# Half heads swapped by DMA, expert weights unsplit in a ring of 19 places, and a reordered router

**Profile.** How to read it: one execution, slowest core, us unless ns; L and a number is a source line. 1 busy time by engine, 2 the same in 40 slices (tenths; PEclk the granted TensorE clock), 3 DMA queues, 4 the chain that set the end, 5 groups by cost and what they waited for, 6 DMA issues and landing times.

```text
span 2807.6 us, 36515 instructions
## 1 busy us (share of the span) xinstructions
PE 2642.6 (94%) x14834; PEld 1992.0 (71%) x14834; DVE 1647.5 (59%) x2744; ACT 1189.3 (42%) x1815; POOL 138.7 (5%) x101
## 2 busy tenths in 40 slices
PE   6999999999999999999999999999999989989878
PEld 4777677888876786767888887676776758745446
DVE  4698556645446488655645455445435534489767
ACT  3226543423334224653424234345322324388765
POOL 0020000000000020000000000000000000033210
PEclk9999999999999999999999999999999989999999
DMA  3112232232221222233223222312111124599982
GB/s 139 61 64 102 72 124 98 90 104 91 92 89 64 77 74 81 85 109 109 90 90 105 90 91 90 120 55 78 58 49 42 35 95 142 205 382 396 401 335 97
DMA packets 64144, 334.95 MB, mean 119 GB/s; under 512 B 9570, under 2 KB 10338, under 8 KB 31076
## 3 DMA queue, kind: packets, MB, share of 16 engines
q1 hardware_dynamic: 58852, 324.15, 32.0%
q0 software_dynamic: 5120, 8.40, 0.9%
HBM read 312.59 MB, written 28.31 MB: 121 GB/s over the span
## 4 chain that ended last, share of the span: by engine, by line
PE 84%; DVE 7%; ACT 5%; issue 3%; DMA 1%; SPq 0%; POOLq 0%; DVEq 0%; ACTq 0%
PE bank L911 15%; PE bank L913 15%; PE bank L912 15%; PE bank L1091 4%; PE bank L1093 3%; PE bank L1092 3%; PE bank L3212 2%; PE bank L3213 2%; PE bank L3228 2%; PE bank L2310 2%; PE bank L1135 2%; PE bank L1165 1%; PE bank L1155 1%; PE bank L1082 1%; PE bank L2297 1%
## 5 line engine op out<-in xcount | busy, mean ns | idle before, releaser
L911 PE MATMUL bank<-XH,wh 128*128 128x512 f32 x1328 | 530.5, 399 | 13.2 <-DVE XL L1387 8.9
L913 PE MATMUL bank<-XH,wl 128*128 128x512 f32 x1328 | 519.6, 391 | 0.0
L912 PE MATMUL bank<-XL,wh 128*128 128x512 f32 x1328 | 519.5, 391 | 0.0
L1346 DVE TENSOR_TENSOR wl<-raw,wh 128x2048 fp32r<-128x2048 f32 (+1 forms) x165 | 364.0, 2208 | 155.6 <-ACT wh L1878 155.6
L1878 ACT ACTIVATE wh<-raw 128x2048 fp32r<-128x2048 f32 (+1 forms) x165 | 303.4, 1840 | 178.7 <-DMA raw<-in_W 178.6
L911 PEld LDWEIGHTS bank<-XH,wh 128*128 128x128 f32 x1328 | 249.8, 188 | 87.9 <-DVE XL L1387 18.2
L912 PEld LDWEIGHTS bank<-XL,wh 128*128 128x128 f32 x1328 | 250.3, 188 | 53.4 <-issue 3.2
L913 PEld LDWEIGHTS bank<-XH,wl 128*128 128x128 f32 x1328 | 249.9, 188 | 53.9
L911 PE MATMUL bank<-arena_rounded,wh 128*128 128x512 f32 x576 | 230.6, 400 | 5.3 <-DVE arena_rounded L1592 3.2
L912 PE MATMUL bank<-arena_rounded,wh 128*128 128x512 f32 x576 | 229.1, 398 | 0.0
L913 PE MATMUL bank<-arena_rounded,wl 128*128 128x512 f32 x576 | 229.0, 398 | 0.0
(11 more groups left out here) (541 smaller groups left out, 4478.8 us busy)
## 6 DMA issues: line engine op xcount, KB each, us to landing
raw<-in_W SPq DMA_DIRECT2D x153, 1024.0 KB, 4.9
arena<-in_WE SPq DMA_DIRECT2D x40, 1024.0 KB, 25.6
wh_full<-in_WE SPq DMA_DIRECT2D x19, 1024.0 KB, 26.9
raw<-in_WE SPq DMA_DIRECT2D x18, 1024.0 KB, 26.4
gsave<-scr SPq DMA_DIRECT2D x48, 256.0 KB, 2.2
scr<-gsave SPq DMA_DIRECT2D x48, 256.0 KB, 3.8
hT<-in_WE SPq DMA_DIRECT2D x12, 1024.0 KB, 26.3
cst<-in_WE SPq DMA_DIRECT2D x7, 1024.0 KB, 26.9
```

The source lines that it names most:

```text
L911: pe.matmul(ps[0:c.stop - c.start, :], h[:, k, c], hi, start=i == 0, stop=False)
L912: pe.matmul(ps[0:c.stop - c.start, :], h[:, k, c], lo, start=False, stop=False)
L913: mm = pe.matmul(ps[0:c.stop - c.start, :], l[:, k, c], hi, start=False, stop=i == len(xs) - 1)
L1346: w_lo.inc(dve.tensor_tensor(wl[:, i % 3, 0:k], raw[:, i % 3, 0:k], wh[:, i % 3, 0:k].bitcast(F32), ALU.subtract), i)
```

**Starting point.**

- time, median of 3 runs (lowest to highest): 2810.83 us (2810.78 to 2810.89)
- profiled execution: its time, its span: 2809.1 us, 2807.6 us
- mean granted TensorE clock: 0.979
- busy share: PE, DVE, ACT, POOL: 94%, 59%, 42%, 5%
- chain that ended last: PE, DVE, ACT, issue, DMA: 84%, 7%, 5%, 3%, 1%
- of it, the rotation matmul (L1082): 1%
- GB/s in slices 34 to 39 of 40 (70 us each): 142, 205, 382, 396, 401, 335

**Computes.**

```python
def first_block(x, p, ...):
    cos, sin = rope_tables(length, D_A)
    for i in range(DEPTH):                       # DEPTH = 2
        u = rms_norm(h, g_mix_norm[i])
        h = h + token_mixers(u, w_in[i], ..., cos, sin)   # heads normed, scaled, rotated
        ...

def hier_moe(x, w_grp, b_grp, w_exp, b_exp, e_gate, e_up, e_down):
    ...                                          # 2 experts for each of 512 tokens, comb = weights
    for e in range(N_EXPERTS):                   # 32
        h = jax.nn.silu(xt @ e_gate[e]) * (xt @ e_up[e])
        out = out + (h * comb[:, e:e + 1]) @ e_down[e]
```

**Change tried.** The rotation matmul goes away: ScalarE writes the scaled head, SyncE swaps its halves with four DMAs of 32 rows each, GpSimd multiplies by sine and by cosine. `RU` gets a third buffer. The expert gate and up blocks are no longer split; the product is plain float32 with 64 columns on alternating halves, and the splits' homes (XH, XL) become ring places, 19 in all. Three expert blocks are loaded among the branches' loads. In the router, small products move ahead of the products that spread the norm rows.

```diff
@@ first projections, TensorE, VectorE, ScalarE, GpSimd
-                        rotate(li, t)
-            def rotate(li, t):
-                ps = opened(("rot", li, t))
-                pe.wait_ge(*(bank.empty(("win", li, t))))
-                mm = pe.matmul(ps, C("rot"), head_at(t), start=True, stop=True)
-                bank.filled(mm, ("rot", li, t))
...
-                            bank.emptied(dve.tensor_scalar(head_at(s), bank.ap(key), K(f"g{HEADS[s][:2]}{li}", 0), None,
-                                                           ALU.mult), key)
...
-                bank.emptied(dve.tensor_tensor(u, bank.ap(key), C("sin"), ALU.mult), key)
...
+                            bank.emptied(act.activation(head_at(s), bank.ap(key), ACT.Copy, scale=K(f"g{HEADS[s][:2]}{li}", 0)), key)
...
-                    pool.wait_ge(*bank.full(("rot", li, t)))
+                    pool.wait_ge(*halved[t % 3]((li, t, 3)))
+                    pool.tensor_tensor(RU[t % 3], RU[t % 3], C("sin"), ALU.mult)
                     cosd.inc(pool.tensor_tensor(head_at(t), head_at(t), C("cos"), ALU.mult), (li, t))
@@ SyncE
+            def swap_halves(li, t):
+                sync.wait_ge(*bank.empty(("win", li, t)))
+                if t >= 3:
+                    sync.wait_ge(*roped(li, t - 3))
+                src, dst = head_at(t), RU[t % 3]
+                for q in range(4):
+                    a, b = 32 * q, 32 * (q ^ 1)
+                    halved[t % 3].inc(sync.dma_start(dst[a:a + 32, :], src[b:b + 32, :]), (li, t, q))
...
+                load_to(n0 + 2)
+                for s in range(20):
+                    if s == 4:
+                        load_to(n0 + 5)
+                    if s % 2:
+                        load_to(n0 + s // 2 + (3 if s < 4 else 4))
+                    t = s if s < 3 else 3 if s == 4 else s - 3
+                    if s != 3 and 0 <= t < 16 and (s < 5 or t > 3):
+                        swap_halves(li, t)
...
-            gates_back(2, SECOND + 24)
+            static = expert_weights_in(sync, range(NE), lambda i, part_: A["WE"][i, part_])
+            load_to(SECOND + 27)
+            sync.wait_ge(*xab_lo(("b", 3)))
+            next(static)
+            for j in (2, 3):
+                sync.wait_ge(*mixed_o((2, 2 * (j - 2) + 1)))
+                gates_in(2, j)
+                load_to(SECOND + 24 + j + 2)
+                next(static)
@@ router, TensorE
-            for i in range(3):
+            for i in range(2):
                 embed_some(i)
             for ti in range(4):
                 gained(0, ti)
+            for i in range(2, 5):
+                embed_some(i)
...
-            for ti in range(4):
-                offset(0, ti)
+            offset(0, 0)
             ps = opened(("basis", 0))
...
+            for ti in range(1, 4):
+                offset(0, ti)
+            for ti in range(2):
                 gained(1, ti)
-            for ti in range(4):
                 offset(1, ti)
             ps = opened(("owner", 0))
...
+            for ti in range(2, 4):
+                gained(1, ti)
+                offset(1, ti)
             ps = opened(("place", 0))
@@ experts, TensorE
-                for q in range(4):
-                    u = 4 * i + q
-                    pe.wait_ge(*moe.lo(u))
...
-                        if k < 7:
-                            pe.matmul(ps, xs_[:, k, :], h[:, kk, :], start=k == 0, stop=False)
-                        mm = pe.matmul(ps[0:SLOT, :], xs_[:, k, 0:SLOT], l[:, kk, :], start=False, stop=False)
...
-                mm = pe.matmul(ps, xs_[:, 7, :], h[:, 1, :], start=False, stop=True)
+                for part_ in range(2):
+                    pe.wait_ge(*moe.landed(i, part_))
+                    w = moe.place(i, part_).rearrange("p (k n) -> p k n", n=512)
+                    for kk in range(4):
+                        k, r0 = 4 * part_ + kk, SLOT * (kk % 2)
+                        mm = pe.matmul(ps[r0:r0 + SLOT, :], xs_[:, k, :], w[:, kk, :], start=k < 2, stop=k >= 6)
...
@@ experts, ScalarE and VectorE: the splits of weights and tokens (cuts_to) are taken out
-                    moe.hi.inc(act.activation(moe.high(cut[0]), moe.unit(cut[0], 0), ACT.Copy), cut[0])
...
-                    moe.lo.inc(dve.tensor_tensor(moe.unit(cut[0], 1), moe.unit(cut[0], 0), moe.high(cut[0]).bitcast(F32),
-                                                 ALU.subtract), cut[0])
```

More of the change, by code:

```diff
@@ L54, in const_table @@
     put("blk", (p[:, None] // 64) == (p[None, :] // 64))
-    swap = (p // 64) * 64 + (p % 64 + 32) % 64
-    put("rot", (p[:, None] == swap[None, :]))
     inv = (np.float32(1) / np.power(np.float32(10000), np.arange(0, 64, 2, dtype=np.float32) / np.float32(64))).astype(np.float32)
@@ L102, with __init__ @@
 class Signal:
-    def __init__(self, sem, events, step=1):
+    def __init__(self, sem, events, step=1, since=0):
         self.sem, self.step, self.order, self.sent = sem, step, list(events), 0
-        self.value = {e: step * (i + 1) for i, e in enumerate(self.order)}
+        self.value = {e: since + step * (i + 1) for i, e in enumerate(self.order)}
+        self.end = since + step * len(self.order)
     def __call__(self, event):
@@ L195, in program @@
         hTr = twin("hT_rounded", [128, KT, T], at)
+        at = here()
         XH = sb("XH", [128, KT, T], F32R)
+        XH_full = twin("XH_full", [128, KT, T], at, F32)
+        at = here()
         XL = sb("XL", [128, KT, T], F32R)
+        XL_full = twin("XL_full", [128, KT, T], at, F32)
         at = here()
@@ L314, in plan_win @@
                         bank.plan(("hbr", li, t), 5)
-                    bank.plan(("rot", li, t), 7 if s > 11 and s % 2 else 6)
         def scores_at(s):
@@ L586, in program @@
         hrec = Signal(sem("hrec"), [(li, g) for li in layers for g in range(4)])
+        halved = [Signal(sem(f"halved{i}_then_e_in{i}"), [(li, t, q) for li in layers for t in range(i, 16, 3) for q in range(4)], 16) for i in range(3)]
         cosd = Signal(sem("cosd"), [(li, t) for li in layers for t in range(16)])
@@ L595, in program @@
         prob = Signal(sem("prob"), [(m, s) for m in range(3) for s in range(len(jobs[m]))])
-        gate_w = [Signal(sem(f"gate_w{i}"), [(m, g) for m in range(3) for g in range(i, 16, 4)], 16) for i in range(4)]
+        gate_w = [Signal(sem(f"gate_w{i}_then_e_in"), [(m, g) for m in range(3) for g in range(i, 16, 4)], 16) for i in range(4)]
         gate_r = [Signal(sem(f"gate_r{i}"), [(m, j, i % 4) for m in range(3) for j in range(i // 4, 4, 2)], 16) for i in range(8)]
@@ L787, in program @@
         YE = [flat(scr[SLOT:128, a:a + 2, :]) for a in (4, 15)]
-        XS = [arr[:, 10240 + 1024 * i:11264 + 1024 * i].rearrange("p (k n) -> p k n", n=128) for i in range(2)]
+        XS = [A3(10240 + 512 * i, 8, SLOT) for i in range(2)]
         HS = A3(14336, 2, SLOT)
-        EH = [flat(x[:, 4 * i:4 * i + 4, :]) for x in (XH, XL) for i in range(2)]
         a_, _ = cparts["cos"]
[L793 to L800, removed]
+        hf = flat(hT[:, :, :])
+        RAW = [raw[:, i, :] for i in range(3)]
+        WH = [wh_full[:, i, :] for i in range(3)]
+        XHL = [flat(x_[:, 4 * i:4 * i + 4, :]) for x_ in (XH_full, XL_full) for i in range(2)]
+        PARTS = ([A_(12288, 2048), A_(0, 2048), A_(2048, 2048), cst[:, a_:a_ + 2048], A_(4096, 2048), A_(6144, 2048),
+                  WH[0], WH[1]] + XHL +
+                 [RAW[0], RAW[1], hf[:, 2048:4096], hf[:, 0:2048], A_(8192, 2048), WH[2], RAW[2]])
+        RAW_AT, HT_AT = (12, 13, 18), (14, 15)
         RING = len(PARTS)
@@ L815, in __init__ @@
                 self.number = {p: n for n, p in enumerate(self.parts)}
-                self.e_in = [Signal(sem(f"e_in{s}"), range(s, len(self.parts), RING), 16) for s in range(RING)]
-                self.hi = Signal(sem("e_hi"), range(4 * NT))
-                self.lo = Signal(sem("e_lo"), range(4 * NT))
+                self.e_in = [Signal(halved[s].sem, range(s, len(self.parts), RING), 16, since=halved[s].end) for s in range(3)]
+                self.e_in += [Signal(sem(f"e_in{s}"), range(s, len(self.parts), RING), 16) for s in range(3, RING - 4)]
+                self.e_in += [Signal(gate_w[s - RING].sem, range(s, len(self.parts), RING), 16, since=gate_w[s - RING].end)
+                              for s in range(RING - 4, RING)]
                 self.half = Signal(sem("e_half"), range(NT))
                 self.gathered = [Signal(sem(f"gathered{s}"), range(s, NT, 3), 16) for s in range(3)]
-                self.xs_hi = Signal(sem("xs_hi"), range(NT))
                 self.lower = Signal(sem("lower"), range(NT))
@@ L840, in place @@
                 return PARTS[(self.number[i, part] + 1) % RING]
[L842 to L848, removed]
         moe = Experts()
@@ L1300, in flip @@
                     if ti == 0:
-                        for i in range(68):
-                            pe.matmul(ps, XH[:, i % 8, 0:128], XL[:, i % 8, :], start=True, stop=True)
```

(74 more changed lines are left out.)

16 lines of the change are left out of this document (4 added, 12 removed).

**Outcome.** The edit hardly moved the run time (-0.39%).

| | before | after |
|---|---|---|
| time, median | 2810.4 us | 2799.3 us |
| ratio, 95% interval | | 0.9961 (0.9948 to 0.9973) |
| profiled execution, span | 2807.6 us | 2796.6 us |
| mean granted TensorE clock | 0.979 | 0.973 |
| busy, PE / DVE / ACT / POOL | 94 / 59 / 42 / 5% | 93 / 52 / 39 / 5% |

The kernel became 11 us faster; 41 us had been predicted, and the time lies outside the range of 2750 to 2791. Measured again beside other kernels, the same code stood at 0.9977 (0.9961 to 0.9993) of the kernel before. So the gain is 0.2 to 0.4%.

What follows compares the result with a forecast made beforehand. The prediction took TensorE to bound nearly all of the kernel, with DMA the limit in the experts. Its sum was 2810.8 - 29 + 3 - 10.5 - 4, about 2770 us, range 2750 to 2791.

Steps and rivals of the forecast that it cites:

- the heads: First projections of both layers: removing 32 rotation matmuls from gapless TensorE saves about 29 us, less up to 3 for late heads.
- the router: Reordered router, taken together with the loads beside the branches: worth within 2 us either way.
- The ring: Experts, limited by DMA: 19 places instead of 15 let four more blocks in early, 4.2 MB at 400 GB/s, 10.5 us.
- No split of the last weights: End of the experts: the last tile no longer waits for ScalarE and VectorE to split its weights, some 4 us.
- The way to a slower kernel that had been named: Late swap DMAs stall 32 heads by 1.5 us or more, ring places never the limit: about 2820 us; slower: 0.04.

**Why the prediction was wrong.**

**The main cause of the outcome.** The kernel became faster by 11 us because the experts became shorter by 17.7 us (260.8 to 243.1) and the first projections of the two layers by 8.2, and it gave 9.4 us back in the reordered router, 4.1 in the tail and 1.4 elsewhere. With 15 ring places instead of 19 the experts took 254.6 us and the kernel 2812.5 us, as much as before the change: the four places are the larger part of the gain. Of the 30 us by which the forecast of 2770 us missed, the heads are 18, the router 9 and the tail 4.

**The ring: right.** The prediction held that DMA limits the experts, so that four more places filled ahead, 4.2 MB at 400 GB/s, are worth 10.5 us; taking the places away cost 11.5 us in the stage. It put TensorE's work for one expert at 6.7 us, below the 7.9 us of its loads. 6.36 us were measured, and the DMA engines stayed full at 392 to 403 GB/s, so DMA was the limit as said.

**No split of the last weights: too small.** 4 us had been predicted for the last expert, which no longer waits until ScalarE and VectorE have split its weights. The experts without the split and with the old 15 places took 254.6 us against 260.8, so leaving out the split gave 6.2 us; how much of that is the last expert's wait was not measured.

**The heads: wrong, and the larger half of the miss.** The prediction held that TensorE runs without a gap in the first projections, so that the 32 matmuls that rotated the heads are worth their sum, put at 29 us (32 times 0.94 is 30.1), less 3 for heads that arrive late. The trace of the change has 4.5 us in layer 0 and 3.7 in layer 1, and with the rotation put back on TensorE and VectorE the kernel took 2805.3 us against 2799.3. The failing step is "the engine is busy when the matmul runs, so its length comes off the end". The premise was not so either: the kernel before already had 8.1 us of waits there in layer 0, 5.0 among the index scores and 3.1 ahead of the first attention score. For this layer, whose 16 matmuls are worth 15.0 us, the two traces tell where they went. TensorE came to the end of its own products 9.4 us earlier (183.1 against 192.5 us), the first attention score only 4.5 us earlier (191.1 against 195.6).

- 4.3 us are waits that the matmul had covered. Ahead of the spread of a key head's factors TensorE needs a result of ScalarE. With the rotation in between it came in time; without it TensorE waits 1.08 us, more than the 0.94 us it saved, four times in this layer. Ten matmuls put back at just these places cost nothing (2797.2 us). The change had also lengthened that path: ScalarE now copies the head between the square and the factor. This is its timeline at the key head of 142 us:

```profile
140.29 0.60 ACT L1929 ACTIVATE scr<-bank 128x512 f32<-128x512 f32 x1 [3.29 <-PE bank L907]
140.79 0.68 ACT L1930 ACTIVATE arena<-bank,sml 128x512 f32<-128x512 f32 x1
141.36 0.63 ACT L1940 ACTIVATE scr<-tiny 128x512 f32<-128x512 f32 x1
```

- Among the index scores TensorE waited 3.9 us instead of 5.0, but 1.7 us are lost to the clock: two stretches of 3.4 us there ran at 1.2 GHz instead of one. That leaves 10.1 us at the end of TensorE's products; 9.4 were measured.

- 4.9 us became a longer wait at the end of the stage, 8.0 us instead of 3.1. The first score needs a bank that VectorE empties only after its share of the top-k search. With half of the search left out, that wait vanished and the first score came 8.2 us earlier.

These are the figures of one profile, and it was a lucky one. In three more profiles whose code is the same up to here the first score of layer 0 came at 192.7, 195.6 and 196.1 us, on the mean of all four 1.7 us ahead of the kernel before and not 4.5. Each of the three has five stretches of 3.4 us at half clock while TensorE works towards that score, 1.7 us lost in each. The kernel before has one, the kernel with the rotation put back none, and those with 10 or 26 matmuls of the rotation's size put in have one each. So a part of what the removed matmuls should have given went into the clock, which the prediction had left out. That the clock holds better with them is seen in nine profiles; why was not tested.

VectorE was freed of two passes per head, 10.1 us less work in layer 0 (126.0 to 115.9), yet let the first score start only 4.5 us earlier. One reason stands in its timeline, where GpSimd's two products per head run beside it. The 0.69 us operation over 128x512 takes 1.11 us here, the one at 180.50 1.54 instead of 0.56, and the one at 183.66, 0.68 us in the kernel before, takes 1.75:

```profile
180.50 1.54 DVE L1499 TENSOR_TENSOR arena<-arena,cst 128x384 f32<-128x384 f32 x1
...
182.62 1.11 DVE L1507 TENSOR_TENSOR arena<-arena,scr 128x512 f32<-128x512 f32 x1
183.66 1.75 DVE L1488 TENSOR_TENSOR arena<-arena,cst 128x512 f32<-128x512 f32 x1
```

GpSimd at the same time:

```profile
178.96 1.29 POOL L2187 TENSOR_TENSOR scr<-scr,cst 128x512 f32<-128x512 f32 x1 [9.48 <-DMA scr<-arena]
180.21 1.41 POOL L2188 TENSOR_TENSOR arena<-arena,cst 128x512 f32<-128x512 f32 x1
181.59 1.60 POOL L2187 TENSOR_TENSOR scr<-scr,cst 128x512 f32<-128x512 f32 x1
183.15 1.71 POOL L2188 TENSOR_TENSOR arena<-arena,cst 128x512 f32<-128x512 f32 x1
```

The Trainium skill, "SBUF — State Buffer", section "Who interferes with whom", says that a VectorE instruction with two inputs in SBUF contends with a GpSimd instruction that reads SBUF, and that the later one is held until the other is done. The two-input operations at 180.50, 182.62 and 183.66 agree, with up to 1.07 us more than alone. No kernel was run that takes this overlap away, so its share of the missing time is read from traces only. Two of them show its size. The changed kernel executed once more and the kernel with 15 ring places are the same up to here, and TensorE ended its products at 188.0 and 187.8 us; yet VectorE let the first score start at 196.1 us in one and at 192.7 in the other. The first two rows are of the changed kernel executed once more, where GpSimd ran on and VectorE's operation took 1.85 us, the other two of the kernel with 15 places, where VectorE's took 0.69 and GpSimd's was the longer one:

```profile
172.36 1.31 POOL L2188 TENSOR_TENSOR arena<-arena,cst 128x512 f32<-128x512 f32 x1
172.37 1.85 DVE L1509 TENSOR_TENSOR arena<-arena,scr 128x512 f32<-128x512 f32 x1
```

```profile
170.99 1.85 POOL L2187 TENSOR_TENSOR scr<-scr,cst 128x512 f32<-128x512 f32 x1
171.00 0.69 DVE L1509 TENSOR_TENSOR arena<-arena,scr 128x512 f32<-128x512 f32 x1
```

The way to a slower kernel that had been named, swaps landing so late that VectorE and the weight split stall at each of the 32 heads, did not come about. In layer 0 of the change VectorE waited for GpSimd's products twice, 5.4 and 8.3 us, both before 57 us, and from there to the first score not at all.

**The router: wrong.** The loads moved ahead and the reordered router had been put at 2 us either way. The router's stage grew from 44.2 to 53.6 us. One stretch of 27.3 us ran at a granted clock of 1.2 GHz, where before there were 6.8 and 3.4 us. In the old order the products that spread the second half of the norm rows run as one block of 32, in the new one in four groups of eight with an offset product behind each. With the old order put back the stage took 46.6 us and the kernel 2794.6 us. The step that failed is the silent one that a product costs the same wherever it stands. The loads moved among the branches were not tested by themselves; the two long stages ahead of the router differ by 1.3 and 0.8 us.

The Trainium skill, "TensorE: Matmul & The Clock Gate", section "HAM oscillation — how this bites in real kernels", ties the fall to half clock to time in which the engine idles between groups of matmuls. In this trace the only wait of TensorE in the 16 us ahead of the fall is 0.7 us long, and then the profile counts it as busy for all 28.0 us from 2425 to 2453 us, with a clock of 0.54, so a busy share of the profile does not show that the clock is safe.

**The tail: not foreseen.** It grew from 84.7 to 88.8 us. The chain after the last down product of the change reads:

```profile
2703.55 1.96 PE bank L3233 x8
2705.53 0.33 SPq L3392
2705.90 18.54 DMA scr<-in_W
2724.47 1.92 ACT cst_rounded L2158
```

In the kernel before, this load is not in the chain. The experts now end while the queue is still full of the tail's own loads; this 1 MB block needed 18.5 us to land. Part of what the experts gain seems to be waited for there again. All eight profiles with unsplit experts had this, 88.1 to 88.8 us; no experiment took the loads away, so the cause is read from the chain only. 1.7 of the 4.1 us are 3.4 us more at half clock (10.2 against 6.8 in the longest stretch).

**What to carry to other kernels.**

A matmul is worth its length only if nothing that stands behind it waits for another engine. Before it is counted as a gain, look at what its successor needs and when that is ready; of 15 us in layer 0, 4.3 went into waits that it had covered and 4.9 into a longer wait for VectorE at the end of the stage. Do not reorder TensorE's products without looking at the clock that they get afterwards. And where one queue bounds a stage, places filled ahead of it pay about their bytes (11.5 us measured, 10.5 by bytes), but the stage behind may wait for the same queue.

**What was not expected of the hardware.**

- Among the index scores, at 75 to 125 us, the granted clock was 0.97, 1.00 and 0.97 in the three profiles with a rotation-sized matmul at nearly every head tile. In the six without, it was 0.83, 0.83, 0.86, 0.93, 0.93 and 0.97 (the last with ten matmuls at the key heads). The same code came to its first attention score at 191.1 us in one profile and at 196.1 us in another, so a single profile of such a stretch is good to about 5 us.
- 10 matmuls of 0.94 us that fill waits cost nothing (2797.2 against 2799.3 us), and 26 of the same that fill none cost 20 us by the medians (2821.2 against 2801.2), 15.1 us in the two stages where they stand.
- The same VectorE operation beside GpSimd took 0.69 us in one profile and 1.85 in another of the same code, and the first attention score came 3.4 us later in the second, with TensorE's products ended at the same time.
